# One ring of sixteen row buffers for both expert tables

### Which function is being tuned?

```
u = u_tab[e_b]                                                     # (token, head, k, 1024)
act = jax.nn.gelu(jnp.einsum('td,thkd->thk', x_b, u), approximate=False)
return jnp.einsum('thk,thkd->td', g_b * act, v_tab[e_b])
```

### What was edited?

The two sets of six buffers become one list `row_buf` of sixteen, with one list of sixteen landing semaphores. Every gather gets a number n in the order in which it is sent (`u_th` and `v_th` give the number of a slot's u and v gather). It uses buffer n mod 16 and waits until gather n-16 has been read: by the dot if that one was a u gather, by the matmuls if it was a v gather. The order in which gathers are sent stays as it was. The numbers run u 0 to 7, u 8 to 15, v 0 to 7, u 16 to 23, v 8 to 15 and so on, and end with the last two v groups.

To have room for 16 KB more a partition, three tiles lose their own place: `cT` is freed after the modulation rows are computed, `num` is the same tile as `ijf`, and `ms` lies in `qlT`, which the sampled attention reads. So the loads of line 1528 now wait for the last attention step (`S_pps`), and stand right ahead of the load of `wuv`.

```diff
-RING = 6
+RING = 16
@@ build
-        cT = sb("cT", [P, DC, DB + 1])
-        landed = [[nc.alloc_semaphore(name=f"{table}_in{i}") for i in range(RING)] for table in "uv"]
+        landed = [nc.alloc_semaphore(name=f"rows_in{i}") for i in range(RING)]
+        with nc.sbuf_tensor("cT", [P, DC, DB + 1], F32) as cT:
+            setup(...)
+            modulation_rows(...)
@@ peer_rows
-    RU, RV, RD = RING, RING, 8
-    ur = [sbuf(s, tag + f"u{i}", [P, D]) for i in range(RU)]
-    vr = [sbuf(s, tag + f"v{i}", [P, D]) for i in range(RV)]
+    RD = 8
+    row_buf = [sbuf(s, tag + f"rows{i}", [P, D]) for i in range(RING)]
-    num = sbuf(s, tag + "num", [P, 2, HK])
+    num = ijf
-    landings = lambda slot, ring: 16 * (layer * (ALL // ring) + slot // ring + 1)
+    u_th = lambda slot: slot if slot < RG else slot // RG * 2 * RG - RG + slot % RG
+    v_th = lambda slot: (slot // RG + 1) * 2 * RG + slot % RG if slot < ALL - RG else slot + ALL
+    landings = lambda n: 16 * (layer * (2 * ALL // RING) + n // RING + 1)
-        ms = sbuf(s, tag + "ms", [P, D])
+        ms = qlT[:, 0].rearrange("p b n -> p (b n)")
@@ sync
             sp.wait_ge(S_ex, NTP)
+            sp.wait_ge(S_pps, PARTS)
             for dst, ls, at in ((gate0_s, 0, 2 * D), (shift_s, 1, 0), (ms, 1, D)):
                 for half in range(2):
                     sp.dma_start(...)
-            sp.wait_ge(S_pps, PARTS)
             sp.dma_start(wuv, ...)
@@ gpsimd
+            def gather(table, slot, n):
+                if n >= RING:
+                    freed, slots = released(n - RING)
+                    pool.wait_ge(freed, slots)
+                pool.indirect_dma_start(row_buf[n % RING][:], None, table, ...).then_inc(landed[n % RING], 16)
+            def released(n):
+                return (S_uf, u_slot[n] + 1) if n in u_slot else (S_vf, v_slot[n] + 1)
-                        if slot >= RU:
-                            pool.wait_ge(S_uf, slot - RU + 1)
-                        rows(u_tab, ur[slot % RU], slot, u_in[slot % RU])
+                        gather(u_tab, slot, u_th(slot))
-                        if slot >= RV:
-                            pool.wait_ge(S_vf, slot - RV + 1)
-                        rows(v_tab, vr[slot % RV], slot, v_in[slot % RV])
+                        gather(v_tab, slot, v_th(slot))
```

More of the change, by code:

```diff
@@ L143, in tiles @@
             body(NTP, 1)
-        landed = [[nc.alloc_semaphore(name=f"{table}_in{i}") for i in range(RING)] for table in "uv"]
+        landed = [nc.alloc_semaphore(name=f"rows_in{i}") for i in range(RING)]
         scratch = nc.dram_tensor("swa_scratch", (DB, DS, H, HD), F32).ap()
         mod_rows = nc.dram_tensor("mod_rows", (DB + 1, 4, 3 * D), F32).ap()
-        setup(nc, a, sbuf, sem, bank, x, ident, cT, stat)
-        modulation_rows(nc, a, sbuf, sem, bank, cT, mod_rows)
+        with nc.sbuf_tensor("cT", [P, DC, DB + 1], F32) as cT:
+            setup(nc, a, sbuf, sem, bank, x, ident, cT, stat)
+            modulation_rows(nc, a, sbuf, sem, bank, cT, mod_rows)
         kept = ExitStack()
@@ L1437, in peer_rows @@
     pair = sbuf(s, tag + "pair", [P, NS])
-    num = sbuf(s, tag + "num", [P, 2, HK])
+    num = ijf
     hot = mod[0][:, 0:2 * D].rearrange("p (k i) -> p k i", i=TOPK)
     bvt, bpt = ranks["all_best"], ranks["all_places"]
-    u_in, v_in = landed
-    landings = lambda slot, ring: 16 * (layer * (ALL // ring) + slot // ring + 1)
+    u_th = lambda slot: slot if slot < RG else slot // RG * 2 * RG - RG + slot % RG
+    v_th = lambda slot: (slot // RG + 1) * 2 * RG + slot % RG if slot < ALL - RG else slot + ALL
+    landings = lambda n: 16 * (layer * (2 * ALL // RING) + n // RING + 1)
     names = "u_free v_free gelu coef diag_ready out_step experts_ready rank_step const_in shifted exp_ready gate_step"
@@ L1525, in _ @@
             sp.wait_ge(S_ex, NTP)
-            for dst, ls, at in ((gate0_s, 0, 2 * D), (shift_s, 1, 0), (ms[:], 1, D)):
+            sp.wait_ge(S_pps, PARTS)
+            for dst, ls, at in ((gate0_s, 0, 2 * D), (shift_s, 1, 0), (ms, 1, D)):
                 for half in range(2):
@@ L1549, in _ @@
         def _(pool):
-            def rows(table, ring, slot, landed):
-                pool.indirect_dma_start(ring[:], None, table, offset(ap=experts[:, slot:slot + 1], axis=0)).then_inc(landed, 16)
+            def gather(table, slot, n):
+                if n >= RING:
+                    freed, slots = released(n - RING)
+                    pool.wait_ge(freed, slots)
+                pool.indirect_dma_start(row_buf[n % RING][:], None, table, offset(ap=experts[:, slot:slot + 1], axis=0)).then_inc(landed[n % RING], 16)
+            def released(n):
+                return (S_uf, u_slot[n] + 1) if n in u_slot else (S_vf, v_slot[n] + 1)
+            u_slot = {u_th(slot): slot for slot in range(ALL)}
+            v_slot = {v_th(slot): slot for slot in range(ALL)}
             for g in range(GROUPS + 1):
@@ L1578, in dot @@
             def dot(slot):
-                dve.wait_ge(u_in[slot % RU], landings(slot, RU))
-                u = ur[slot % RU]
+                dve.wait_ge(landed[u_th(slot) % RING], landings(u_th(slot)))
+                u = row_buf[u_th(slot) % RING]
                 nc.vector.scalar_tensor_tensor(out=u[:], in0=u[:], scalar=1.0, in1=h2[:, tile_of(slot), :], op0=ALU.mult, op1=ALU.mult,
@@ L1700, in sample_step @@
                     dve.wait_ge(S_xr, 1)
-                    nc.vector.scalar_tensor_tensor(out=h2[:, NTP, :], in0=x[:, NTP, :], scalar=sq[:, 1:2], in1=ms[:],
+                    nc.vector.scalar_tensor_tensor(out=h2[:, NTP, :], in0=x[:, NTP, :], scalar=sq[:, 1:2], in1=ms,
                                                    op0=ALU.mult, op1=ALU.mult).then_inc(S_nd, 1)
@@ L1873, in mix @@
                 pe.wait_ge(S_d, slot + 1)
-                pe.wait_ge(v_in[slot % RV], landings(slot, RV))
-                d, v = diag[slot % RD], vr[slot % RV]
+                pe.wait_ge(landed[v_th(slot) % RING], landings(v_th(slot)))
+                d, v = diag[slot % RD], row_buf[v_th(slot) % RING]
                 pe.matmul(bank[0][0:m, :], d[:, 0:m], v[:, 0:512], start=first, stop=last)
```

### What does the profiler show before the change?

How to read it: one execution, slowest core, us unless ns; L and a number is a source line. 1 busy time by engine, 2 the same in 40 slices (tenths; PEclk the granted TensorE clock), 3 DMA queues, 4 the chain that set the end, 5 groups by cost and what they waited for, 6 DMA issues and landing times. The chain is left out here.

```text
span 5554.6 us, 41706 instructions
## 1 busy us (share of the span) xinstructions
PE 3896.2 (70%) x11081; PEld 1879.6 (34%) x11081; DVE 2569.7 (46%) x6419; ACT 974.8 (18%) x2603; POOL 2643.8 (48%) x2407
## 2 busy tenths in 40 slices
PE   2477787888888888676658877846656665666565
PEld 0244443444444444243214543512222222222221
DVE  1125285555554554456422632854444444444433
ACT  0122112333333332111010311100100110100101
POOL 0000005666666666667730000066666666666775
PEclk7799898999999999888878558967877787787788
DMA  9300118998989889999970011178988898898898
GB/s 350 119 6 0 55 56 305 316 337 321 326 313 334 310 314 330 350 349 328 340 270 4 0 51 46 47 264 312 323 317 308 319 330 306 322 325 310 309 340 288
DMA packets 509377, 1381.48 MB, mean 249 GB/s; under 512 B 84466, under 2 KB 176691, under 8 KB 508276
## 3 DMA queue, kind: packets, MB, share of 16 engines
q0 software_dynamic: 331776, 1208.11, 60.5%
q1 hardware_dynamic: 176996, 170.89, 9.6%
q10 hardware_dynamic: 432, 0.44, 0.0%
HBM read 1374.86 MB, written 6.09 MB: 249 GB/s over the span
## 5 line engine op out<-in xcount | busy, mean ns | idle before, releaser
L1876 PE MATMUL bank<-px_v,px_d 128*128 128x512 f32 (+1 forms) x2304 | 1354.0, 673 | 1130.3 <-DMA px_v<-in_peer_v,px_experts 1044.6
L1581 DVE SCALAR_TENSOR_TENSOR px_u<-px_u,h 128x1024 f32<-128x1024 f32 x1152 | 1379.8, 1223 | 1420.1 <-DMA px_u<-in_peer_u,px_experts 1409.1
L1551 POOL DMA_INDIRECT px_u<-in_peer_u,px_experts x1152 | 1271.3, 1104 | 1016.5 <-DVE px_experts L1625 400.1
L1551 POOL DMA_INDIRECT px_v<-in_peer_v,px_experts x1152 | 1320.7, 1146 | 682.4 <-PE bank L1877 417.8
L1877 PE MATMUL bank<-px_v,px_d 128*128 128x512 f32 (+1 forms) x2304 | 1286.5, 642 | 0.0
L1876 PEld LDWEIGHTS bank<-px_v,px_d 128*128 128x128 f32 (+1 forms) x2304 | 442.2, 206 | 1707.5 <-issue 1148.8
L1877 PEld LDWEIGHTS bank<-px_v,px_d 128*128 128x128 f32 (+1 forms) x2304 | 468.9, 204 | 660.2 <-issue 660.2
L1780 ACT ACTIVATE px_d<-ident,px_coef 128x128 f32<-128x128 f32 x1024 | 344.2, 391 | 1401.4 <-DVE px_coef L1591 1384.6
L1386 PE MATMUL bank<-pk_hT,pk_w 128*128 128x512 f32 x512 | 228.4, 600 | 0.0
L1662 DVE TENSOR_REDUCE px_ntop<-bank 128x1 f32<-128x512 f32 (+1 forms) x72 | 46.0, 639 | 387.0 <-PE bank L1899 386.4
L1386 PEld LDWEIGHTS bank<-pk_hT,pk_w 128*128 128x128 f32 x512 | 96.3, 193 | 109.6 <-issue 109.6
(11 more groups left out here) (350 smaller groups left out, 3899.5 us busy)
## 6 DMA issues: line engine op xcount, KB each, us to landing
mr_w<-in_w_mod SPq DMA_DIRECT2D x24, 2048.0 KB, 20.1
px_room<-in_cache_mla_ckv SPq DMA_DIRECT2D x256, 128.0 KB, 4.1
px_u<-in_peer_u,px_experts POOLq DMA_INDIRECT x1152, 6.3
px_v<-in_peer_v,px_experts POOLq DMA_INDIRECT x1152, 6.1
pk_w<-in_peer_w_q SPq DMA_DIRECT2D x32, 512.0 KB, 3.7
px_room<-in_peer_w_q SPq DMA_DIRECT2D x16, 512.0 KB, 8.4
mod_prompt<-mod_rows SPq DMA_DIRECT2D x4, 1536.0 KB, 6.1
sp_w<-in_swa_w_qkv SPq DMA_DIRECT2D x1, 6144.0 KB, 19.0
```

The source lines that it names most:

```text
L1551: pool.indirect_dma_start(ring[:], None, table, offset(ap=experts[:, slot:slot + 1], axis=0)).then_inc(landed, 16)
L1581: nc.vector.scalar_tensor_tensor(out=u[:], in0=u[:], scalar=1.0, in1=h2[:, tile_of(slot), :], op0=ALU.mult, op1=ALU.mult, accum_out=dots[: ...
L1876: pe.matmul(bank[0][0:m, :], d[:, 0:m], v[:, 0:512], start=first, stop=last)
```

### How fast was the old version?

| | us |
|---|---|
| time, median of 3 runs (5547.41 to 5565.53) | 5549.97 |
| the profiled execution | 5556.81 |
| its span, from the first to the last instruction | 5554.6 |
| PE busy | 3896.2 (70%) |
| DVE busy | 2569.7 (46%) |
| POOL busy | 2643.8 (48%) |
| ACT busy | 974.8 (18%) |
| gather queue's packets, share of 16 DMA engines | 60.5% |

### What was predicted before the run?

Compute waits for rows, and POOL, which sends the gathers, is the one engine whose account fills each stage. -150 - 55 - 200 + 5 = -400 us from the profiled 5556.81 gives 5157, as a median 5150; range 5010 to 5390.

### What happened to the run time?

The kernel now needs 9.2% less time.

The changed kernel takes 5043.93 us in the median of 4 runs (5032.95 to 5050.27), the kernel before 5555.45 us beside it. The ratio is 0.9076, 95% interval 0.9053 to 0.9100: 9% faster. Forecast were 5150 us and a range from 5010 to 5390. The profiled execution took 5044.04 us with a span of 5041.9.

The account below looks back on a forecast made before the run.

Parts of the forecast that it names:

- Eight and eight; the buffer waits go: Both row stages: the ring amounts to eight buffers a table; all POOL's buffer waits gone would give 599 us, before limits.
- The covers named: Second row stage: u buffers are free some 18 us before wanted, v buffers with 9 us to spare.
- Limit one, POOL against DVE: Second row stage: dots lengthen POOL's gathers by 0.38 us each, so 1649 to 1728 us, a gain of 166 to 245.
- Limit two, the transfers: Second row stage: 1664 us at 362 GB/s, 1756 at 343; with POOL's account, 1694 taken, -200 us.
- First part of the first stage: First row stage during sampled attention: PE as third limit gives -132 to -223; -150 us taken, bounds 0 and -223.
- rival A: First stage doesn't move, bound by PE, ACT and DVE handing over attention steps: -250 us, 5300; chance 0.14.
- Rest of the first stage: First row stage after the sampled attention: -36 by 362 GB/s, -89 by POOL waits; -55 us taken, bounds -20 and -89.
- The later loads: Six row loads moved ahead of the load of `wuv`: it comes 3 us late, once; cost +5 us, bounds 0 and +15.
- B: Transfers bound at the best 100 us shown of each stage, 358 and 343 GB/s: -294 us, 5256; chance 0.17.
- D: Slower: PE idles for later v rows in the first stage and its clock drops to 0.79: 5856 us; chance 0.04.
- E: No change: transfers, busy 0.89 to 0.95, are all there is already and only queue longer: 5550 us; chance 0.05.
- C: All covers hold and dots cost POOL no more than now: -223 - 89 - 249 + 5 = -556, 4994 us; chance 0.10.

Follow-up runs that it names:

- eight_eight: The changed kernel with two rings of eight buffers, one for each table, instead of the one of sixteen: 5049.27 us, 0.9090 of the kernel before.
- eight_six: The changed kernel's memory plan with eight buffers for u rows and six for v rows: 5336.1 us, 0.9589 of the kernel before.
- six_eight: The changed kernel's memory plan with six buffers for u rows and eight for v rows: 5365.29 us, 0.9661 of the kernel before.
- half_rows: The changed kernel with gathers of 2 KB rows, half the bytes, so results differ: 5073.9 us, second stage 1688.5 us for 1619.8.
- half_dot: The changed kernel with dots over 512 of 1024 columns, all bytes moved, so results differ: 4880.51 us, 0.8771 of the kernel before.
- tokens_psum: The changed kernel with the second stage's dots reading the tokens in PSUM, nothing left out: 4911.33 us, 0.8843 of the kernel before.
- narrow_mix: The changed kernel with each slot's second pair of matmuls over 256 of 512 columns, so results differ: 5013.02 us, 0.9008 of the kernel before.
- half_rows_half_dot: The changed kernel with 2 KB rows and dots over 512 columns together, so results differ: 4840.78 us, 0.8716 of the kernel before.
- wuv_first: The changed kernel with the load of `wuv` issued ahead of the six other loads: 5042.34 us, 0.9075 of the kernel before.
- six_six: The changed kernel's memory plan and moved loads, with six buffers for each table as before: 5553.84 us, 1.0002 of the kernel before.

### Why was the prediction right?

The direction and the range held, and the mechanism is the one named. Two sizes were off, the first part by 53 us and the second stage by 74; less the 17 us that the tails behind the last gathers take back, they make the 106 us between 5150 and 5044.

- *Eight and eight; the buffer waits go.* Right in the second stage, 308.7 to 12.8 us, and largely in the first, 416.5 to 131.5. Over both 725 became 144, not under 100. Of the other signs the mean gather (1.10 us), 372 GB/s and the missing dips came; landing at 7 to 10 us in the second stage did not (6.5), which already spoke against a limit in the transfers there. The covers named hold in the second stage: eight_eight has the same gain, and eight_six and six_eight show that each table needs its own.
- *Limit one, POOL against DVE.* Right as the bound of the second stage, shown by half_rows (bytes halved, no gain), half_dot and tokens_psum. Sized at 0.38 us a dot, it measured (1268.6 - 1152 x 0.94)/576 = 0.32; POOL's account came to 1620 for 1649.
- *Limit two, the transfers.* Here the forecast failed. I took 362 and 343 GB/s for a ceiling and moved the stage from POOL's 1649 up to 1694. They were the rate at which POOL sent: in the 24 us at 362 GB/s it has 16 gathers, 18.16 us of work and 4.8 in gaps, so it is the engine that fills that window. The ceiling is 405 GB/s over a whole stage (tokens_psum). Dropping this step gives -245 for -200; measured -274. The 402 GB/s over 24 us of the first stage stood in the earlier trace rows and was the better sign.
- *First part of the first stage.* -150 forecast, -203 measured. The limit read from PE at 92.36% was not there (narrow_mix). The handing over did not hold the part at its old length either, and rival A fell with that: DVE waits 321.9 us for PE ahead of its maxima (386.4 before), 28% of the part as before (29%). Whether it has a share in what bounds the part now is open, as half_rows_half_dot settled nothing.
- *Rest of the first stage.* -55 forecast, -53 measured, in part by luck: it was taken between 362 GB/s as a ceiling (-36), which isn't one, and all buffer waits gone (-89), of which 65.4 of 110.3 us stayed.
- *The later loads.* The wait was named and mis-sized: 3 us forecast, 20.05 measured. Both the six loads ahead of it and the denser transfers have a part: without those loads ahead the wait is gone (wuv_first), and with them but with six buffers a table it is 5.5 us (six_six). Its cost of +5 is not seen: six_six 1.0002, wuv_first no faster.
- *Outside the stages*, 17 us were lost that the prediction doesn't have: 1.8 ahead, 8.5 between, 6.8 behind. The last two are the longer tails of matmuls behind the last gathers (7.6 and 7.1 us longer); some 2 us are left, not looked into.
- *Rivals.* B (transfers bound at 358 and 343) is refuted by 378 GB/s in the first part and 372 in the second stage; D by the clock, which rose to 0.98; E by the time. C came near in sum (-556 for -512.7): it had -249, -223 and -89 where -274, -203 and -53 were measured.

The rule on two SBUF inputs (the Trainium skill, "SBUF — State Buffer", section "Who interferes with whom") is borne out: with one of the dot's operands in PSUM the gathers of the second stage fall from 1.10 to 0.956 us. The Trainium skill's 358 GB/s ("DMA: Bandwidth & Descriptors", section "Specifications") is not a cap for this one core, which moved 405 GB/s for 1480 us: it stands there as a stack's bandwidth divided by two cores, and this kernel runs on one.

### What carries over to other kernels?

Where an engine issues in groups, count for each issue how many issues lie between it and the one that it waits for: two rings of six with groups of eight had only six for the last two of a group, and twelve shared in the order sent gave 7% with no more room. A high rate seen in a kernel that waits for its own issues is no ceiling; count the issues in the window first, since an issuer that fills it sets the rate, and halve the bytes if in doubt. And when an issuing engine fills its account, ask what makes its instructions long: here a neighbour's second operand in SBUF.

### What did the runs show of the hardware that was not expected?

- One core took gathered rows of 4 KB from HBM at 405 GB/s over a whole stage of 1480 us, with DMA at 1.02 of the time busy.
- A dot with both operands in SBUF cost the gathers beside it 0.32 (changed kernel) to 0.44 us (half_rows); from PSUM the mean gather is 0.956 us, against a median of 0.937, and the dot is no slower.
- Halving the bytes of the gathers made a stage 69 us longer; why is open.
- A wait of 20 us on PE cost nothing that the times show (0.9069 with it, 0.9075 without), while DMA was busy 1.02 of the time around it.
